# Rope halves of queries exchanged by VectorE, split softmax sums, added squares, other first and last steps

## Chip, cores and metric
The kernel runs on all 8 cores of one Trainium2 chip. The metric is the device time of the slowest core, in microseconds. Cores 2b and 2b+1 share batch b of four.

## Reference, cut to what matters
One layer of a decoder on x (4, 4096, 1024), all in float32:
```
h = h + 0.5 * swiglu(rmsnorm(h), gate1, up1, down1)        # hidden width 2816
z = rmsnorm(h) @ w_in -> c_q 256 | c_kv 128 | k_rope 64 | z_pool 512
a = causal attention, 4 heads: q = rmsnorm(c_q) @ w_q_up -> 128 + 64 (rope), k/v from rmsnorm(c_kv)
p = windowed means (2, 4, 8, 16) minus token, one linear per group
h = h + concat(a, p) @ w_out
h = h + cross-attention of rmsnorm(h) into 256 memory tokens
h = h + 0.5 * swiglu(rmsnorm(h), gate2, up2, down2)
out = rmsnorm(h)
rope: [x1 cos - x2 sin, x1 sin + x2 cos] on halves of 32
```

## The kernel before
Activations lie transposed, 128 channels to a partition group and tokens along the free dimension. A batch is split by tokens. The even core takes the first 2608 tokens as six tiles of 512, 512, 512, 512, 256 and 304 (`FIRST`); the odd core computes keys of all eight tiles of 512 (`LAST`), but queries and all that follows only for tiles 5 to 7 (464, 512 and 512 tokens), so it is a different program ("late").

`Plan` writes the order of every engine's instructions before the kernel is built. Streams of jobs (norms, the units of the FFN, downs, attention, ring loads) compete; each job has an assumed cost, and the one that can start first goes next, ties by the priorities `p_*` in `ORDER`. PSUM has 8 banks, given out by rank (`norm`, `unit`, `sc`, ...). The order is fixed on each engine; semaphores join the engines.

The FFN runs in `STEPS`: a step is a set of tiles and one of four passes over the 22 hidden blocks of 128. A unit is a gate and an up matmul group of 8 matmuls each (L1078) for one hidden block and one tile; the down groups (L1089) follow, one per 128 output channels. Gate/up weights (`d_wgu`, 512 KB after conversion to bfloat16) and down weights (`d_wd`) come by GpSimd's queue into slots; x, tables and the ring of 256 KB blocks (win_s, wo_s, xk_s, vo_s) by SP's queue. The down weights of a step are loaded once, and all its tiles use them. The last tile of the odd core is cut in two pieces of 256 columns for the last step.

A norm (`norm`): ScalarE squares each of 8 channel blocks (L1272), TensorE sums them over partitions with a matmul of ones (L1069) into one bank, ScalarE takes Ln (L1277) and Exp (L1282), VectorE multiplies (L1411). In a "paired" norm VectorE first adds two squares (L1418), so 4 matmuls do; the norms in `single` use 8.

Attention: a score job `sc` (L1181) has four matmuls, two heads with 128 channels and two heads with 64 rope rows that share the array side by side. The order of the two kinds alternates, so that of two score jobs in a row the rope parts touch. With `four=1` banks for two score jobs are taken at once; otherwise a stream asks for two at a time, and any other job that is ready can come between:
```
bs4 = (yield from self.banks.get(self.k["sc"], 4)) if two and self.k["four"] else ()
...
bs = bs4[2 * x:2 * x + 2] if bs4 else (yield from self.banks.pair(self.k["sc"]))
```
 ScalarE takes Exp (L1360), TensorE multiplies by the values (`pv`, L1191), VectorE adds the probabilities in float32 (`acc`, L1580), and `s_tail` sums them over partitions by a float32 matmul of ones (`as`, L1199), then Ln, Exp and a product on VectorE (L1586). Rope of queries: two matmul groups (`qr`, L1166; the second with the halves exchanged in the weights), each multiplied by a table (`rq1`, L1501), then an addition (`rq`, L1508). The keys' rope (L1488) takes both halves from one projection.

The first step begins with x of tile 0 in four parts on SP, one gate/up block on GpSimd and x of tile 1 behind. The program ends with the norm `fin` of each tile and its output.

## Time and profile before
| | us |
|---|---|
| median of 3 runs | 1776.43 |
| lowest | 1775.67 |
| the profiled execution | 1780.42 |
| its span, core 0 (slowest) | 1778.9 |
| TensorE busy on core 0 | 1715.1 |
| VectorE busy on core 0 | 1052.4 |

The profile is of one execution. Busy time of an engine counts each instruction from its start to its end, and matmuls overlap in it, so the step from one start to the next in the timeline is the better price. An L number is a line of the kernel before.

### The profile page before, as it was taken

The numbers are of one execution on the slowest core, as the hardware profiler recorded it, in microseconds if no ns is written. First come the engines' busy times: TensorE is split into PE (matmuls) and PEld (weight loads), VectorE is DVE, ScalarE is ACT, GpSimd is POOL, SyncE is SP. The second block draws the span as 40 slices with busy tenths as digits, with TensorE's granted clock in tenths as the row PEclk, the third lists the DMA queues.
The fourth block names the chain that finished last, engine by engine and source line by source line (L and its number), as shares of the span: only waits on it lengthen the run. The fifth ranks groups of instructions, "written<-read, shape, count | busy, mean of one in ns | idle before, by whom it ended". The sixth has DMA issues, their size and how long they took to land.

```text
span 1778.9 us, 31666 instructions; the slowest of 8 cores (1755.2 to 1778.9 us)
## 1 busy us (share of the span) xinstructions
PE 1715.1 (96%) x9310; PEld 899.4 (51%) x9483; DVE 1052.4 (59%) x2013; ACT 802.8 (45%) x1658; POOL 168.0 (9%) x321
## 2 busy tenths in 40 slices
PE   5999999999999999999999999999999998999996
PEld 2444454445455455445554445445555565555454
DVE  3574513257767576575576866466767754544456
ACT  4623232154626444454545562545636544433344
POOL 1011211000000000000010001000001120111110
PEclk9999999999999999999999999999999999999998
DMA  9499977633344334414543236443546666565554
GB/s 212 77 166 176 166 153 132 168 62 62 82 100 99 97 62 106 119 23 97 126 75 80 42 70 125 100 77 71 119 101 129 138 119 150 79 101 94 86 83 153
DMA packets 102429, 190.24 MB, mean 107 GB/s; under 512 B 26544, under 2 KB 48560, under 8 KB 101360
## 3 DMA queue, kind: packets, MB, share of 16 engines
q0 software_dynamic: 45584, 100.22, 37.1%
q1 hardware_dynamic: 56672, 87.89, 16.3%
q8 instruction: 86, 1.41, 0.3%
q14 instruction: 87, 0.71, 0.1%
HBM read 266.28 MB, written 21.74 MB: 162 GB/s over the span
## 4 chain that ended last, share of the span: by engine, by line
PE 90%; DMA 6%; issue 1%; DVE 1%; ACT 1%; POOL 0%; SPq 0%; DVEq 0%; ACTq 0%; POOLq 0%
PE ps L1078 42%; PE ps L1089 21%; PE ps L1181 5%; PE ps L1233 4%; PE ps L1219 4%; PE ps L1142 4%; PE ps L1211 3%; PE ps L1191 3%; PE ps L1069 2%; DMA arena<-w_out 1%; PE ps L1199 1%; DMA arena<-x 1%; DMA arena<-w_mkv 1%; DMA arena<-win_s 1%; DMA arena<-vo_s 1%
## 5 line engine op out<-in xcount | busy, mean ns | idle before, releaser
L1078 PE MATMUL ps<-arena 128*128 128x512 bf16 (+2 forms) x4149 | 809.0, 347 | 8.1 <-DVE arena L1411 2.6
L1078 PEld LDWEIGHTS ps<-arena 128*128 128x128 bf16 x4224 | 411.0, 98 | 366.8 <-issue 17.4
L1089 PE MATMUL ps<-arena 128*128 128x512 bf16 (+2 forms) x2058 | 413.0, 346 | 5.7 <-DMA arena<-w_out 1.2
L1448 DVE SCALAR_TENSOR_TENSOR arena<-ps,arena 128x512 f32<-128x512 f32 (+2 forms) x384 | 228.8, 608 | 158.7 <-PE ps L1089 154.7
L1089 PEld LDWEIGHTS ps<-arena 128*128 128x128 bf16 x2112 | 202.5, 98 | 178.6 <-issue 10.2
L1433 DVE TENSOR_TENSOR arena<-ps,arena 128x512 bf16<-128x512 f32 (+2 forms) x264 | 160.2, 608 | 133.6 <-PE ps L1078 114.4
L1422 DVE TENSOR_TENSOR arena<-ps,arena 128x512 f32<-128x512 f32 (+2 forms) x213 | 125.1, 588 | 174.7 <-ACT arena L1294 174.2
L1360 ACT ACTIVATE arena<-ps 128x512 bf16<-128x512 f32 (+6 forms) x316 | 131.2, 464 | 173.3 <-PE ps L1181 147.2
L1286 ACT ACTIVATE arena<-ps 128x512 f32<-128x512 f32 (+2 forms) x213 | 110.0, 517 | 188.7 <-PE ps L1078 166.4
L1272 ACT ACTIVATE arena<-arena 128x512 f32<-128x512 f32 (+5 forms) x248 | 129.7, 553 | 126.0 <-DVE arena L1418 79.2
L1411 DVE SCALAR_TENSOR_TENSOR arena<-arena 128x512 bf16<-128x512 f32 (+5 forms) x248 | 151.0, 658 | 32.6 <-ACT arena L1282 32.3
L1620 POOL DMA_DIRECT2D arena<-wgu x109 | 57.6, 528 | 928.8 <-PE ps L1078 885.1
L1294 ACT ACTIVATE arena<-arena 128x512 f32<-128x512 f32 (+2 forms) x213 | 116.8, 548 | 16.2 <-ACT arena L1290 1.1
L1290 ACT ACTIVATE arena<-arena 128x512 f32<-128x512 f32 (+2 forms) x213 | 117.2, 550 | 14.7 <-ACT arena L1286 0.4
L1580 DVE TENSOR_TENSOR arena<-arena 128x512 f32<-128x512 f32 (+5 forms) x268 | 123.6, 505 | 0.3 <-DVE arena L1580 0.2
L1181 PE MATMUL ps<-arena 128*128 128x512 bf16 (+11 forms) x627 | 109.6, 316 | 0.4 <-issue 0.2
L1219 PE MATMUL ps<-arena 128*128 128x512 bf16 (+2 forms) x380 | 76.0, 351 | 5.1 <-DMA arena<-xk_s 4.9
L1069 PE MATMUL ps<-arena 128*128 128x512 bf16 (+2 forms) x192 | 61.6, 352 | 20.0 <-ACT arena L1272 19.5
L1181 PEld LDWEIGHTS ps<-arena 64*128 64x128 bf16 (+2 forms) x632 | 43.0, 95 | 73.2 <-issue 47.0
L1233 PE MATMUL ps<-arena 128*128 128x512 bf16 (+2 forms) x379 | 74.3, 352 | 4.6 <-DMA arena<-vo_s 4.3
L1142 PE MATMUL ps<-arena 128*128 128x512 bf16 (+2 forms) x378 | 74.8, 346 | 2.2 <-DMA arena<-win_s 1.7
L1298 ACT ACTIVATE arena<-ps 128x512 bf16<-128x512 f32 x51 | 30.8, 604 | 99.7 <-PE ps L1078 99.7
(101 smaller groups left out, 1117.8 us busy)
## 6 DMA issues: line engine op xcount, KB each, us to landing
arena<-wgu POOLq DMA_DIRECT2D x110, 512.0 KB, 6.0
arena<-wdb POOLq DMA_DIRECT2D x80, 192.0 KB, 3.7
arena<-wda POOLq DMA_DIRECT2D x80, 160.0 KB, 3.7
arena<-win_s SPq DMA_DIRECT2D x48, 256.0 KB, 3.2
arena<-wo_s SPq DMA_DIRECT2D x48, 256.0 KB, 3.4
arena<-xk_s SPq DMA_DIRECT2D x48, 256.0 KB, 3.2
arena<-vo_s SPq DMA_DIRECT2D x48, 256.0 KB, 3.4
outT<-arena SPq DMA_DIRECT2D x16, 512.0 KB, 3.4
```

The lines of the kernel that those rows point to most:

```text
L1078: ins = e.matmul(ps[:, b, 0:self.fw(which, t)], lhsT=wt[:, 0 if kind == "gate" else 1, kc, :], rhs=self.ffn_in(which, t, kc), start=kc == ...
L1089: ins = e.matmul(ps[:, b, 0:N], lhsT=wt[:, (f - f0) * 128:(f - f0 + 1) * 128], rhs=self.product(si, f, t), start=f == f0, stop=f == f1 - 1)
L1142: ins = e.matmul(ps[:, b, 0:N], lhsT=wt[:, kc * 128:(kc + 1) * 128], rhs=self.UN[:, kc, part], start=kc == 0, stop=kc == 7)
L1181: ins = e.matmul(ps[0:kw, b[h], n0:n1], lhsT=self.KR[pr, ks] if rope else self.KVN[:, ks], rhs=self.QPE[pr, p, n0:n1] if rope else self.QA ...
L1219: ins = e.matmul(ps[:, b, 0:self.wq[t]], lhsT=wt[:, kc * 128:(kc + 1) * 128], rhs=self.HN[:, kc, 0:self.wq[t]], start=kc == 0, stop=kc == 7)
L1233: ins = e.matmul(ps[:, b, 0:self.wq[t]], lhsT=wt[:, kk * 128:(kk + 1) * 128], rhs=self.PX[:, kk, 0:self.wq[t]], start=kk == 0, stop=kk == 7)
L1272: e.activation(out=sq[j.slot][:, 0:N], in_=src, func=AF.Square).then_inc(S["sq"], 1)
L1360: e.activation(out=self.PT[j.slot][0:kw, n0:n1], in_=ps[0:kw, b, n0:n1], func=AF.Exp, scale=float(192.0 ** -0.5)).then_inc(S["ex"], 1)
L1411: e.scalar_tensor_tensor(out=dst, in0=src, scalar=SC[:, col:col + 1], in1=self.RSTD[j.slot][:, 0:N], op0=ALU.mult, op1=ALU.mult).then_inc( ...
L1422: e.tensor_tensor(out=self.EX[j.slot][:, 0:N], in0=ps[:, b, 0:N], in1=self.EX[j.slot][:, 0:N], op=ALU.mult).then_inc(S["m1"], 1)
L1433: e.tensor_tensor(out=self.product(si, f, t), in0=ps[:, b, 0:N], in1=silu[:, 0:N], op=ALU.mult).then_inc(S["prod"], 1)
L1448: e.scalar_tensor_tensor(out=h, in0=ps[:, b, 0:self.fw(which, t)], scalar=0.5, in1=h, op0=ALU.mult, op1=ALU.add).then_inc(S["dadd"], 1)
```

## The change
Rope of queries keeps one matmul group per pair of heads; VectorE multiplies it once by the cosines and in four parts of 32 partitions by the sines, each written to the partitions of the other half, and subtracts. The rope weights halve. The softmax sum reads the float32 sums as two bfloat16 halves: the upper 16 bits as they are, and the rest, which VectorE puts in the lower 16 bits (`lo`). Squares are added by VectorE in groups of 2, 4 or 8 (`added`, per norm), so a norm has 8 to 1 matmuls of ones; the norms of query latents too. `stick` (odd program) puts a second score job behind the first if it can start then. The even core's last tile is cut in 176 and 128 columns for the last step, the odd core's in 256, 128 and 128, and the downs of the last step go piece by piece, with their weights loaded for each. At the start three gate/up blocks wait for the second part of x, and x of tile 1 waits for the first block; a first Ln on ScalarE loads the table. All costs, delays, priorities and bank ranks of the planner are new, so the order changes throughout; a matmul job may be planned before all its operands are there (`lead`). `deep=2` (even program) loads ring blocks two ahead.
```
-PIECES = {False: {}, True: {8: (7, 0, 256), 9: (7, 256, 512)}}
-LAST_OUT = {False: (0, 1, 2, 3, 4, 5), True: (5, 6, 8, 9)}
+E5 = FIRST[5][1]
+PIECES = {False: {6: (5, 0, E5 - 128), 7: (5, E5 - 128, E5)}, True: {8: (7, 0, 256), 9: (7, 256, 384), 10: (7, 384, 512)}}
+LAST_OUT = {False: (0, 1, 2, 3, 4, 6, 7), True: (5, 6, 8, 9, 10)}
+LAST_DOWNS = {False: ((4,), (6,), (7,)), True: ((8,), (9,), (10,))}
-                  (1, (0, 1), ALL, True), (1, (2, 4), (0, 1, 2), True), (1, (3, 5), (0, 1, 2), True), (1, (2, 3), (3,), True), (1, (4, 5), (3,), True)),
+                  (1, (0, 1), ALL, True), (1, (2, 4), (0, 1, 2), True), (1, (3, 5), (0, 1, 2), True), (1, (2, 3), (3,), True), (1, (4, 6, 7), (3,), True)),
-    False: dict(norm=1, ntail=2, unit=7, down=9, prep=9, proj=3, small=0, sc=9, pv=9, tail=2, out=7, xs=9, xo=3, xsum=8,
+    False: dict(norm=1, ntail=0, unit=3, down=8, prep=2, proj=3, small=1, sc=8, pv=6, tail=2, out=1, xs=4, xo=6, xsum=5,
...
-              p_keys=3, p_q=5, p_pool=8, p_exp=5, p_acc=6, p_tail=1, p_radd=8, p_xexp=3, four=0, early_out=4,
+              p_keys=6, p_q=0, p_pool=8, p_exp=7, p_acc=6, p_tail=5, p_radd=5, p_xexp=6, four=1, early_out=4,
-              single=(('ffn1', 0), ('ffn1', 2), ('ffn1', 4), ('ffn2', 0), ('ffn2', 3), ('fin', 3), ('fin', 4), ('fin', 5), ('mix', 1), ('mix', 2), ('mix', 4), ('mix', 5), ('xat', 4), ('xat', 5)),
+              deep=2, stick=0,
+              added={('ffn1', 0): 8, ('ffn1', 1): 4, ('ffn1', 2): 8, ('ffn1', 3): 8, ('ffn1', 4): 1, ('ffn1', 5): 4, ('ffn2', 0): 4, ('ffn2', 1): 4, ('ffn2', 2): 2, ('ffn2', 3): 8, ('ffn2', 4): 4, ('ffn2', 5): 8, ('fin', 0): 4, ('fin', 1): 8, ('fin', 2): 8, ('fin', 3): 1, ('fin', 4): 4, ('fin', 6): 8, ('fin', 7): 8, ('mix', 0): 8, ('mix', 1): 8, ('mix', 2): 8, ('mix', 3): 8, ('mix', 4): 8, ('mix', 5): 8, ('qn', 0): 1, ('qn', 1): 4, ('qn', 2): 4, ('qn', 3): 4, ('qn', 4): 4, ('qn', 5): 2, ('xat', 0): 2, ('xat', 1): 8, ('xat', 2): 8, ('xat', 3): 8, ('xat', 4): 8, ('xat', 5): 2},
...
-    True: dict(norm=0, ntail=2, unit=5, down=7, prep=7, proj=4, small=6, sc=0, pv=4, tail=0, out=8, xs=5, xo=5, xsum=8,
+    True: dict(norm=8, ntail=9, unit=8, down=2, prep=3, proj=9, small=4, sc=9, pv=8, tail=0, out=6, xs=0, xo=7, xsum=7,
...
-              p_keys=1, p_q=2, p_pool=2, p_exp=4, p_acc=4, p_tail=6, p_radd=4, p_xexp=5, four=1, early_out=2,
+              p_keys=5, p_q=2, p_pool=4, p_exp=0, p_acc=2, p_tail=2, p_radd=0, p_xexp=3, four=0, early_out=2,
-              single=(('ffn1', 0), ('ffn1', 2), ('ffn1', 4), ('ffn1', 6), ('ffn2', 5), ('ffn2', 6), ('fin', 6), ('fin', 8), ('fin', 9), ('mix', 7), ('xat', 6)),
+              deep=1, stick=1,
+              added={('ffn1', 0): 2, ('ffn1', 1): 8, ('ffn1', 2): 1, ('ffn1', 3): 8, ('ffn1', 4): 8, ('ffn1', 5): 8, ('ffn1', 6): 4, ('ffn1', 7): 4, ('ffn2', 5): 8, ('ffn2', 6): 8, ('ffn2', 7): 4, ('fin', 5): 2, ('fin', 6): 2, ('fin', 8): 2, ('fin', 9): 8, ('fin', 10): 1, ('mix', 0): 8, ('mix', 1): 4, ('mix', 2): 8, ('mix', 3): 4, ('mix', 4): 4, ('mix', 5): 4, ('mix', 6): 2, ('mix', 7): 8, ('qn', 5): 8, ('qn', 6): 2, ('qn', 7): 4, ('xat', 5): 8, ('xat', 6): 4, ('xat', 7): 2},
...
-    LAT = {"pe": 0.30, "act": 0.12, "dve": 0.12, "pool": 0.15}
+    LAT = {"pe": 0.26, "act": 0.21, "dve": 0.20, "pool": 0.15}
+    LATER = {"sc": 0.17, "up": 0.34, "down": 0.31, "rsq": 0.28, "sq": 0.23, "acc": 0.26}
...
+            if self.stick and j.kind == "sc":
+                s.head = next(s.gen)
+                if s.head is not None and s.head.kind == "sc" and (self.start(s.head) or 1e9) < self.free["pe"] + 0.05:
+                    j, s.head = s.head, None
+                    self.put(j)
...
-        P.put(Job("pool", "d_wgu", (0, 0), 0, (), slot=0, sem="d_wgu0", inc=16, size=1 << 20), head=True)
-        self.wgu_at[0, 0] = 0
-        self.wgu_slots.idle.pop(0)
-        for i in range(2):
-            P.put(self.x_load(1, i), head=True)
+        for f in range(HEAD):
+            P.put(Job("pool", "d_wgu", (0, f), 0, [("x", 0, 1)], slot=f, sem="d_wgu%d" % f, inc=16, size=1 << 20, lag=LAGS[f]), head=True)
+            self.wgu_at[0, f] = f
+            self.wgu_slots.idle.pop(0)
         P.put(Job("dve", "ones", (), 0.4, ()))
+        P.put(Job("act", "warm", (), 0.1, [("ones",)], table="ln"))
...
     def s_x(self):
+        for i in range(2):
+            yield self.x_load(1, i, [("d_wgu", 0, 0)])
...
-    def paired(self, n):
-
-        return n[0] not in ("kvn", "qn", "mem") and n not in self.k["single"]
+    def added(self, n):
+
+        if n[0] in ("kvn", "mem"):
+            return 1
+        most = self.k["added"].get(n, 2)
+        return min(most, 2) if n[0] == "qn" else most
...
-        pairs = self.paired(n)
+        many = self.added(n)
         for c in range(nc):
-            if pairs and c % 2 == 0:
+            if many > 1 and c % many == 0:
...
+            if many > 1:
+                if c % many == 0:
+                    first, before = sl, got
+                    continue
+                yield Job("dve", "sqa", n + (c,), 0.064 + 0.54 * w, [before, got], slot=(first, sl))
+                got = before = ("sqa",) + n + (c,)
+                self.sq_slots.put(sl, got)
+                if c % many != many - 1:
+                    continue
+                sl = first
...
+            for g, m in itertools.product(range(len(self.downs[si])), range(8)):
                 sl, freed = yield from self.wd_slots.get()
-                self.wd_at[si, m] = sl
-                yield Job("pool", "d_wd", (si, m), 0, (), slot=sl, freed=freed, sem="d_wd%d" % sl, inc=16, size=65536 * nf)
+                self.wd_at[si, m, g] = sl
+                yield Job("pool", "d_wd", (si, m, g), 0, (), slot=sl, freed=freed, sem="d_wd%d" % sl, inc=16, size=65536 * nf)
...
+                b, bf = yield from self.banks.get(self.k["small"])
+                yield Job("pe", "qr", (t, p), 0.004 + 0.428 * w, [("app", "qn", t, 1)], bank=b, freed=bf)
                 for x in range(2):
-                    b, bf = yield from self.banks.get(self.k["small"])
-                    yield Job("pe", "qr", (t, p, x), 0.432 * w, [("app", "qn", t, 1)], bank=b, freed=bf)
-                    yield Job("dve", "rq1", (t, p, x), 0.16 + 0.54 * w, [("qr", t, p, x), ("ct" if x == 0 else "st", t)], bank=b, freed=tf)
-                    self.banks.put(b, ("rq1", t, p, x))
-                yield Job("dve", "rq", (t, p), 0.70, [("rq1", t, p, 0), ("rq1", t, p, 1)] + gone)
+                    yield Job("dve", "rq1", (t, p, x), (0.064 + 0.54 * w) * (4 if x else 1), [("qr", t, p), ("ct" if x == 0 else "st", t)], bank=b, freed=tf)
+                self.banks.put(b, ("rq1", t, p, 1))
...
+            yield Job("dve", "lo", (t, p, e), 0.064 + 0.54 * self.wq[t] / 512, [("acc", t, p, nk - 1, e)])
...
-                e.matmul(ps[:, b, 0:n1], lhsT=self.ONES32, rhs=self.ACC[h][:, 0:n1], start=True, stop=True).then_inc(S["as"], 1)
+                w.wait_ge(*D["lo", t, p, h])
+                e.matmul(ps[:, b, 0:n1], lhsT=self.ONES, rhs=self.ACCH[h][:, 0:n1, 1], start=True, stop=False)
+                e.matmul(ps[:, b, 0:n1], lhsT=self.ONES, rhs=self.ACCH[h][:, 0:n1, 0], start=False, stop=True).then_inc(S["as"], 1)
...
+                done = k[-1] % many == many - 1
+                e.tensor_tensor(out=(self.SQH if done else self.SQ)[one][:, 0:N], in0=self.SQ[one][:, 0:N], in1=self.SQ[two][:, 0:N], op=ALU.add).then_inc(S["sqa"], 1)
...
+                if x:
+                    for r in (32, 0, 96, 64):
+                        ins = e.tensor_tensor(out=self.T12[1][r ^ 32:(r ^ 32) + 32, 0:N], in0=ps[r:r + 32, b, 0:N], in1=self.ST[r:r + 32, own], op=ALU.mult)
+                    ins.then_inc(S["rq1"], 1)
+                else:
+                    e.tensor_tensor(out=self.T12[0][:, 0:N], in0=ps[:, b, 0:N], in1=self.CT[:, own], op=ALU.mult).then_inc(S["rq1"], 1)
...
+            elif kind == "lo":
+                t, p, h = k
+                w.wait_ge(*D["acc", t, p, self.nk[t] - 1, h])
+                n1 = self.wq[t]
+                e.tensor_tensor(out=self.ACCH[h][:, 0:n1, 0], in0=self.ACC[h][:, 0:n1], in1=self.ACCH[h][:, 0:n1, 1], op=ALU.subtract).then_inc(S["lo"], 1)
...
-        e.dma_start(out=self.WGU[0], in_=self.dr["wgu"][0][0]).then_inc(S["d_wgu0"], 16)
+        e.wait_ge(S["d_h0_1"], 16)
+        for f in range(HEAD):
+            e.dma_start(out=self.WGU[f], in_=self.dr["wgu"][0][f]).then_inc(S["d_wgu%d" % f], 16)
...
-    qb = np.concatenate([qa[:, :, 32:64], qa[:, :, 0:32]], axis=2)
-    wqr = np.concatenate([qa.reshape(256, 256), qb.reshape(256, 256)], axis=1)
+    wqr = qa.reshape(256, 256)
```

## Rows read from the trace of the kernel before

**Rows 1.** Spans and mean granted TensorE clock of the cores.
```profile
core 0: 1778.9 us, clock 0.994
core 1: 1755.2 us, clock 0.997
...
core 3: 1764.6 us, clock 0.994
core 4: 1770.1 us, clock 0.995
```
**Rows 2.** Busy time of the page, core 0: engines, share of the span, instructions.
```profile
PE 1715.1 (96%) x9310; PEld 899.4 (51%) x9483; DVE 1052.4 (59%) x2013; ACT 802.8 (45%) x1658; POOL 168.0 (9%) x321
```
**Rows 3.** Stretches of core 3: length, busy time by engine, granted clock, DMA share, GB/s.
```profile
50.00:1700.00 1650.00, 1633.61 (x7855) 737.78 (x7854) 967.72 (x1592) 713.85 (x1281) 185.23 (x350) 1.00 0.55 104
1350.00:1400.00 50.00, 48.31 (x245) 19.90 (x243) 43.75 (x81) 32.14 (x63) 3.69 (x7) 1.00 0.40 71
```
**Rows 4.** Waits of TensorE on core 0: us in total, times, longest.
```profile
PE ps L1219 <- DMA arena<-xk_s: 4.9, 2, 4.0
...
PE ps L1078 <- DVE arena L1422: 0.5, 1, 0.5
```
**Rows 5.** A stretch of core 0, columns as in rows 3.
```profile
1450.00:1500.00 50.00, 44.49 (x293) 29.20 (x295) 19.45 (x41) 25.27 (x59) 6.22 (x12) 0.97 0.77 174
```
**Rows 6.** Timeline of TensorE, core 0: start, us, what; a matmul of ones.
```profile
919.01 0.38 PE L1069 MATMUL ps<-arena 128*128 128x512 bf16 x1
919.23 1.89 PE L1078 MATMUL ps<-arena 128*128 128x512 bf16 x8
```
**Rows 7.** The same timeline at a float32 softmax sum.
```profile
1389.17 0.68 PE L1199 MATMUL ps<-arena 128*128 128x304 f32 x2
1389.68 0.71 PE L1089 MATMUL ps<-arena 128*128 128x256 bf16 x5
```
**Rows 8.** The same timeline at one rope group of queries.
```profile
458.25 0.59 PE L1166 MATMUL ps<-arena 128*128 128x512 bf16 x2
458.69 1.04 PE L1078 MATMUL ps<-arena 128*128 128x256 bf16 x8
```
**Rows 9.** TensorE at one score (core 0), then at two in a row (core 1).
```profile
1340.06 0.66 PE L1181 MATMUL ps<-arena 128*128 128x304 bf16 x4
1340.65 0.69 PE L1191 MATMUL ps<-arena 128*128 128x304 bf16 x4
...
1306.72 1.67 PE L1181 MATMUL ps<-arena 128*128 128x512 bf16 x8
1308.22 1.73 PE L1078 MATMUL ps<-arena 128*128 128x464 bf16 x8
```
**Rows 10.** Groups by line and shape on VectorE, core 0: busy, mean ns, idle before.
```profile
L1418 DVE TENSOR_TENSOR arena<-arena 128x512 bf16<-128x512 f32 x52 | 35.6, 686 | 12.5 <-ACT arena L1272 12.3
...
L1488 DVE TENSOR_TENSOR arena<-ps,arena 64x512 f32<-64x512 f32 x8 | 5.5, 686 | 4.6 <-PE ps L1142 4.4
```
**Rows 11.** The start on core 0: one row of the chain, then the timeline.
```profile
2.94 14.42 DMA arena<-x
...
20.99 5.39 DVE L1411 SCALAR_TENSOR_TENSOR arena<-arena 128x512 bf16<-128x512 f32 x8 [17.67 <-ACT arena L1282]
21.89 5.22 PE L1078 MATMUL ps<-arena 128*128 128x512 bf16 x8 [2.57 <-DVE arena L1411]
27.50 3.62 PE L1078 MATMUL ps<-arena 128*128 128x512 bf16 x8
```
**Rows 12.** DMA queue of GpSimd, core 0, 8 to 12 us: packets, MB, share.
```profile
q0 software_dynamic: 123, 0.48, 70.9%
```
**Rows 13.** The same queue over the whole span, from the page.
```profile
q0 software_dynamic: 45584, 100.22, 37.1%
```
**Rows 14.** The end: timeline of core 0, then of core 3.
```profile
1751.32 8.09 PE L1089 MATMUL ps<-arena 128*128 128x304 bf16 x66
...
1768.54 3.65 DVE L1411 SCALAR_TENSOR_TENSOR arena<-arena 128x304 f32<-128x304 f32 x8 [1.22 <-ACT arena L1282]
...
1739.20 10.42 PE L1089 MATMUL ps<-arena 128*128 128x256 bf16 x91 [0.57 <-DVE arena L1433]
...
1757.56 3.26 DVE L1411 SCALAR_TENSOR_TENSOR arena<-arena 128x256 f32<-128x256 f32 x8 [1.14 <-ACT arena L1282]
```

259 lines of the change are left out of this document (130 added, 129 removed).

## Prediction
> **What bounds the kernel now.** I began with the spans of the cores. Cores 0, 2, 4 and 6 run one program and need 1770 to 1779 us, cores 1, 3, 5 and 7 run another and need 1755 to 1765 us [rows 1]. The even cores set the end today, by 14 us (1778.9 against 1764.6), and a change must be priced on both programs: what one loses alone does not count once the other is longer. The busy line of the page shows TensorE at 96% of the span and VectorE at 59% [rows 2]. The stretches say the same: on core 3, from 50 to 1700 us, TensorE is busy for 1633.6 of 1650 us [rows 3], so only 16.4 us of idle time lie there. What remains idle lies at the start and at the end. So a matmul that goes away in the middle is worth its issue spacing, as long as nothing new is late, and work moved to VectorE is free while it fits beside. The waits of core 0 show what else can go: 4.9 us for blocks of xk_s, in two waits [rows 4], behind which the granted clock of that stretch is 0.97 [rows 5], that is, part of it at 1.2 and not 2.4 GHz.
>
> **The parts that take TensorE work away.** A matmul of ones over 512 squares advances the engine by 0.22 us (919.01 to 919.23) [rows 6], which is 512 columns at 2.4 GHz plus a trifle, so I count columns. By the two tables `single` and `added`, the sums of squares fall from 202 to 82 matmuls on an even core and from 170 to 86 on an odd one. Weighted by tile widths that is 51,072 and 43,864 columns less: 21.3 us even, 18.3 us odd.
> The float32 matmul of a softmax sum over 304 columns lasts 0.51 us (1389.17 to 1389.68) [rows 7], four times its 0.127 us of columns. Two bfloat16 matmuls take two times, if the new operand, every second bfloat16 of a float32 buffer, streams at full rate. No row has a strided moving operand: bound it by half rate (gain nothing) and full rate. I take full rate, since every row with adjacent elements, of two types, moves one column a cycle per pass. Full rate saves half: 4 sums a tile, 8.7 us even (2608 columns), 5.0 us odd (1488 columns).
> The Trainium skill, page SBUF — State Buffer, section "Door 1: The DMA port swizzle", has lines of 16 bytes which want at least two hits each; a step of 4 bytes hits a line four times, which speaks for full rate. By it the 5.0 us hold, and with half rate they would be 0; no run here shows it yet.
> The weight block of that group is half as large, which nothing waits for. The second rope group of a pair, two matmuls of 512, advances the engine by 0.44 us (458.25 to 458.69) [rows 8]. Two pairs a tile: 4.4 us even, 2.5 us odd.
>
> **Scores.** One score by itself (four matmuls, two of them on 64 rows side by side) takes 0.59 us at 304 columns, where three times its columns are 0.38 us; so entering and leaving the 64-row part costs 0.21 us. Two scores back to back, eight matmuls of 512 columns, take 1.50 us against 1.28 us of columns: 0.22 us for both [rows 9]. A pair thus saves 0.21 us. In the order that the code writes, even cores have 18 pairs among 158 scores, odd ones 82 among 168. On even cores `four=1` now takes four banks at once, as the odd program did before; I expect 75 pairs: 57 more, 12 us. On odd cores `four` goes to 0 and `stick=1` comes. `stick` puts the second score next only if two banks are free in that moment. With `four=0` the even program got 18 pairs; at worst the odd one falls to 20, which costs 62 x 0.21 = 13 us, at best nothing. I take the middle, a loss of 6.5 us.
>
> **VectorE.** A float32 addition of 512 takes 0.686 us [rows 10]. Added: 128 additions of squares even, 92 odd; 24 and 12 subtractions for the low half; and three more instructions at each of 12 and 6 rope steps. An instruction on 64 partitions takes as long as one on 128 (0.686 against 0.686) [rows 10], so four on 32 partitions cost four times one. Odd: (92 + 12 + 18) x 0.686 = 84 us, which brings VectorE of core 3 from 968 us in the middle [rows 3] to at most 1052 of 1650 us: 64%, and it stays beside TensorE. It costs where an answer comes late: the fullest stretch, 1350 to 1400 us, has VectorE at 43.75 of 50 us [rows 3], and one norm there brings 7 additions, 4.8 us, into its 6.2 us of room. The trace has no chain of 7 additions. Bounds: 0 us, or the excess if two norms meet there, 2 x 4.8 - 6.2 = 3.4 us, five times over, 17 us. I take 2 us odd, 3 us even.
> The Trainium skill, page VectorE: DVE Perf Modes, section "Two Vector instructions with no wait between them", says that an instruction that starts in another group of 32 partitions than the one before waits until that one has finished. That speaks against the four-part rope step: its parts then cannot overlap and each costs its whole 0.686 us, instead of the spacing of additions in a row. The sum above already uses the whole duration, so by the page it stands, and by the spacing it would be some us less on VectorE alone.
>
> **The first step.** Today the last part of the first tile lands 14.42 us after its issue, at 17.4 us, and the first gate matmul starts at 21.89 us [rows 11]. Between 8 and 12 us 70.9% of the transfer engines' time went to the queue of GpSimd, which carries one weight block there [rows 12]. The change holds that block back until the second part of x has landed and the second tile until the block has. The 4 us x 0.71 = 2.8 us go to x, and ScalarE loads its table earlier, behind the memset of ones; the last of seven additions in a row comes in instead of a sum (+0.7 us). What is next late is the held block: 0.5 MB at the queue's own pace, 3.5 us (100.22 MB in 37.1% of 1778.9 us are 152 GB/s [rows 13]), from about 12 us, so it lands at 16 us, before the norm ends at about 18.5. Two waits are added. On GpSimd all weight loads queue behind the wait for x, and the gates of the first tile wait for them; on SP the tiles 1 and 2, the memory and all later loads queue behind the wait for the block, and the norm of tile 1 waits for that, with some 17 us of matmuls of tile 0 as cover (five units of 3.45 us). Gain 3.5 us, bounds 0 (the block is late after all) and 5. The first matmuls run at 0.43 us, half speed, until 31 us [rows 11]; that only moves along.
>
> **The last step.** On core 0 the last norm's products begin at 1768.54 us and the span ends at 1778.9, while the last down matmul is over at 1759.4: 19.5 us of tail. On core 3 the last products start at 1757.56, and the downs end at 1749.6: 15.0 us of tail to the end of its span [rows 1, 14]. The last piece becomes 128 columns wide with its downs last. Eight products take 5.39 us at 512 columns [rows 11] and 3.26 at 256 [rows 14], so about 2.2 at 128. With one addition, square, sum and two functions at such widths (2 us) and the same 3 us to the landing of the output, the tail is 7 us. Against it stands the weight queue: the down weights are now loaded once per piece, 24 loads instead of 8, 0.197 MB each, 1.3 us at 152 GB/s. Seven slots are filled ahead, so 17 loads hang on freed slots: 17 x 1.3 + 3.7 us until the last has landed, 26 us after the first down. TensorE has 20.6 us (odd) and 17.8 us (even) for the same stretch. So stalls of 5 and 8 us come in. Against today's order, in which the downs of both pieces alternate at the end, I get 2 us gained odd and 6 us even; bounds -5 and +9.
>
> **Order and prefetch.** All costs of the planner change, so every queue is written anew. From the rows this cannot be followed; it can give back at most the 16.4 us of idle time [rows 3], or add as much. I take 5 us gained on odd cores, 6 us on even ones, where `deep=2` fetches ring blocks two ahead: the waits of [rows 4] and the slow clock behind them. These loads move ahead on SP's queue past other transfers alone.
>
> **The sum.** Odd, from core 3: 1764.6 - 18.3 - 5.0 - 2.5 + 6.5 + 2 - 3.5 - 2 - 5 = 1736.8 us. Even, from core 0: 1778.9 - 21.3 - 8.7 - 4.4 - 12 + 3 - 3.5 - 6 - 6 = 1720.0 us. The odd cores become the slowest. The profiled execution took 1780.42 us for a span of 1778.9, so 1.5 us lie around it: 1738.3 us. That execution is 4 us above the median of 1776.43, but by waits of core 0, which no longer counts, so I take nothing off: 1738 us, 2.2% less.
>
> **Rivals.** (a) The odd order keeps its pairs and closes more gaps: 6.5 us back, and 6 us more of the 16.4: 1725 us. For it: the odd waits are short and spread; against: `four=0`.
> (b) VectorE is late in full stretches: the upper bound of 17 us in place of 2: 1753 us. For it: 43.75 of 50 us; against: the longest such wait in the middle is 0.5 us today [rows 4].
> (c) The last step stalls on its weights on even cores and they stay last: the 6 us become -9, the pairs don't come: 1778.9 - 34.4 + 3 - 3.5 + 9 - 4 = 1749, with 1.5: 1750 us.
> (d) The change doesn't do what it says for scores: odd cores lose nearly all pairs: 1738 + 6.5 = 1745 us.
> (e) Slower than before: the additions sit on the path of each norm, VectorE serves the norms behind products, and TensorE waits for all that is added. If all 84 us are exposed, 1736.8 - 2 + 84 + 1.5 = 1820 us. It decides once more than 40 us, half of them, are exposed. Against it: TensorE has work of other tiles beside nearly every norm.
>
> **How the numbers follow.** Forecast 0.48, (a) 0.22, (b) 0.14, (c) 0.06, (d) 0.07, (e) 0.03. The likeliest is 1738 us. The range 1718 to 1758 takes in (a) to (d) and the bounds of the start, the end and the order; it leaves out (e) and about a tenth at the edges. A measurement of this kernel can tell about 2% from no change; that bound is 1741 us. Below it lie (a) and most of the forecast: 0.59 faster, 0.39 within 2%, 0.02 slower by more.
>
> **What the profile after would show.** Line of the ones-matmul: 82 and 86 in place of 202 and 170. The softmax sum: bfloat16, two matmuls of about 0.21 us at 512. Scores in groups of eight on even cores, fewer of them on odd ones. VectorE 60 to 66% busy. First gate at 18 to 19 us. The tail behind the last down about 7 us, with waits on wdb ahead of it. Odd cores longer than even ones. I am wrong if the middle has new waits of TensorE on VectorE of more than some us in all, if the odd cores keep all their pairs, or if the last loads hold the end.

## The result, and the profile after

The changed kernel takes 1793.27 us (median; 1776.43 before). The ratio is 1.0089, with a 95% interval of 1.0077 to 1.0102: it is slower by 0.9%, where I had forecast 1738 us, 2.2% less. In some executions the cores of one die run at a lower clock and take longer; the ratios and intervals here leave these out. Spans and granted clocks of the cores, to be held against [rows 1]:
```profile
core 0: 1778.0 us, clock 0.985
core 1: 1791.4 us, clock 0.990
...
core 3: 1775.8 us, clock 0.993
core 4: 1782.4 us, clock 0.987
core 5: 1786.8 us, clock 0.990
```
The busy line of the page, now of core 1; [rows 2] is of core 0, which runs the other program:
```profile
PE 1712.9 (96%) x8402; PEld 781.8 (44%) x8402; DVE 1093.9 (61%) x1849; ACT 769.5 (43%) x1422; POOL 205.0 (11%) x391
```
Before the change core 1 had 1714.7 us of TensorE and 1024.6 us of VectorE, so its TensorE is about as busy as it was in us, though its work became less. On core 0 TensorE went from 1715.1 to 1691.6 us. Two stretches of core 3 (length, busy time of PE, PEld, DVE, ACT and POOL, granted clock, DMA share, GB/s), against [rows 3]:
```profile
50.00:1700.00 1650.00, 1618.16 (x7759) 726.36 (x7758) 1023.35 (x1689) 708.70 (x1275) 184.54 (x349) 1.00 0.54 104
1350.00:1400.00 50.00, 49.48 (x246) 20.75 (x245) 42.21 (x78) 29.44 (x57) 4.38 (x9) 1.00 0.52 89
```
From 50 to 1700 us TensorE now idles 31.8 us instead of 16.4. VectorE has 56 us more to do there, and in the stretch that I feared it is not fuller than before.

To see where the time went, I cut each span at two matmuls: the first gate, and the first gate of the last step, found by counting the gate and up matmuls from the end (192 of them before, 288 with a third piece). Medians of the four cores of a program, in us:
```
                  until first gate   middle    last step to the end
odd  before            22.3          1680.7         59.2
odd  after             22.3          1695.8         67.6
even before            21.4          1673.4         77.3
even after             19.1          1662.6         98.2
```
So odd cores, which are now the slowest, lose 15.1 us in the middle and 8.4 in the last step. Even cores lose 20.9 in the last step and win 10.8 in the middle, where my terms had promised 49. (Work can move over such a cut, so the parts are less sure than the whole.)

What grows in the middle of odd cores are waits for transfers: from 50 to 1700 us TensorE waits for them 24 to 29 us, against 7 to 11 before, and for VectorE 4 to 5 us, against 2 to 4. The longest waits of TensorE on core 5 (total, times, longest) from 50 to 1700 us, first before the change:
```profile
PE ps L1116 <- DMA arena<-w_mkv: 4.3, 3, 2.3
PE ps L1142 <- DMA arena<-win_s: 2.2, 1, 2.2
```
and after it:
```profile
PE ps L1249 <- DMA arena<-xk_s: 9.3, 1, 9.3
PE ps L1118 <- DMA arena<-wda: 8.8, 4, 3.7
PE ps L1106 <- DMA arena<-wgu: 5.2, 4, 2.8
PE ps L1145 <- DMA arena<-w_mkv: 2.7, 2, 1.9
PE ps L1152 <- DMA arena<-w_mqT: 2.1, 2, 1.1
PE ps L1106 <- DVE arena L1443: 1.6, 4, 0.7
```
Behind the longest wait, 24 matmuls of 512 columns take 6.95 us, where they take 5.34 us at the full clock. The stretch of core 5 around it, columns as above, has a granted clock of 0.90, that is, part of it at 1.2 and not 2.4 GHz:
```profile
1500.00:1550.00 50.00, 40.69 (x182) 18.03 (x180) 25.89 (x42) 19.34 (x35) 5.82 (x11) 0.90 0.88 201
```
The end of core 0 (start, us, what, and in brackets the idle time before it and what ended it), against [rows 14]:
```profile
1725.42 0.82 PE L1118 MATMUL ps<-arena 128*128 128x256 bf16 x6
...
1742.33 0.97 PE L1118 MATMUL ps<-arena 128*128 128x176 bf16 x6 [1.63 <-DMA arena<-wdb]
1744.60 1.04 PE L1118 MATMUL ps<-arena 128*128 128x176 bf16 x6 [1.30 <-DMA arena<-wdb]
...
1758.92 0.31 PE L1097 MATMUL ps<-arena 128*128 128x176 bf16 x1 [7.98 <-DVE arena L1452]
1759.15 3.36 PE L1118 MATMUL ps<-arena 128*128 128x128 bf16 x30
1767.42 0.26 PE L1097 MATMUL ps<-arena 128*128 128x128 bf16 x1 [4.92 <-DVE arena L1452]
```
Downs wait for their weights one by one, and then TensorE waits twice for a chain of seven additions. From 1750 us on the granted clock of this core is 0.56, nearly all at 1.2 GHz. The first chain on VectorE, with eight products of another norm ahead of it:
```profile
1752.11 3.32 DVE L1443 SCALAR_TENSOR_TENSOR arena<-arena 128x256 f32<-128x256 f32 x8 [0.98 <-ACT arena L1315]
1755.35 0.33 DVE L1452 TENSOR_TENSOR arena<-arena 128x176 f32<-128x176 f32 x1
1755.85 0.34 DVE L1452 TENSOR_TENSOR arena<-arena 128x176 f32<-128x176 f32 x1 [0.17 <-DVE arena L1452]
```
Each addition needs the one before it and starts 0.51 us after it: its own 0.34 us, and 0.17 us in which VectorE waits for its own result.

### The profile page after: what moved, and what is told of

Read it like the earlier page. It is cut to its first block, busy times and chain, and to the rows that moved or that the text cites. A ratio compares the mean times of both kernels' runs of the same rounds, so it can differ in the third digit from the quotient of the medians.

```text
span 1791.4 us, 28524 instructions; the slowest of 8 cores (1775.8 to 1791.4 us)
## 1 busy us (share of the span) xinstructions
PE 1712.9 (96%) x8402; PEld 781.8 (44%) x8402; DVE 1093.9 (61%) x1849; ACT 769.5 (43%) x1422; POOL 205.0 (11%) x391
## 4 chain that ended last, share of the span: by engine, by line
PE 79%; DMA 12%; DVE 3%; issue 3%; ACT 1%; POOL 0%; SPq 0%; DVEq 0%; ACTq 0%; POOLq 0%
PE ps L1106 38%; PE ps L1118 19%; PE ps L1210 6%; PE ps L1220 4%; PE ps L1171 3%; PE ps L1249 2%; PE ps L1263 2%; PE ps L1241 2%; DMA arena<-wgu 2%; DMA arena<-x 2%; DMA arena<-w_in 2%; DMA arena<-wdb 1%; DVE arena L1443 1%; DMA arena<-wda 1%; DMA arena<-pos 1%
## 5 line engine op out<-in xcount | busy, mean ns | idle before, releaser
L1106 PE MATMUL ps<-arena 128*128 128x512 bf16 (+3 forms) x4064 | 868.4, 370 | 11.0 <-DMA arena<-wgu 4.9
L1118 PE MATMUL ps<-arena 128*128 128x512 bf16 (+3 forms) x2032 | 435.8, 369 | 17.0 <-DMA arena<-wda 8.0
L1482 DVE SCALAR_TENSOR_TENSOR arena<-ps,arena 128x512 f32<-128x512 f32 (+3 forms) x368 | 237.6, 660 | 147.2 <-PE ps L1118 146.2
L1467 DVE TENSOR_TENSOR arena<-ps,arena 128x512 bf16<-128x512 f32 (+3 forms) x254 | 166.8, 659 | 225.2 <-PE ps L1106 201.1
L1393 ACT ACTIVATE arena<-ps 128x512 bf16<-128x512 f32 (+3 forms) x336 | 167.4, 567 | 79.5 <-PE ps L1210 73.4
L1305 ACT ACTIVATE arena<-arena 128x512 f32<-128x512 f32 (+6 forms) x224 | 123.7, 579 | 178.4 <-DVE arena L1452 116.1
L1619 DVE TENSOR_TENSOR arena<-arena 128x512 f32<-128x512 f32 (+4 forms) x312 | 179.2, 639 | 0.1
L1456 DVE TENSOR_TENSOR arena<-ps,arena 128x512 f32<-128x512 f32 (+3 forms) x142 | 89.7, 634 | 122.0 <-ACT arena L1327 121.7
L1443 DVE SCALAR_TENSOR_TENSOR arena<-arena 128x512 bf16<-128x512 f32 (+6 forms) x224 | 141.3, 691 | 20.4 <-ACT arena L1315 20.4
L1210 PE MATMUL ps<-arena 128*128 128x512 bf16 (+7 forms) x672 | 139.4, 366 | 0.1
L1668 POOL DMA_DIRECT2D arena<-wdb x112 | 59.2, 528 | 281.7 <-PE ps L1118 277.0
L1323 ACT ACTIVATE arena<-arena 128x512 f32<-128x512 f32 (+3 forms) x142 | 83.5, 588 | 10.6
L1327 ACT ACTIVATE arena<-arena 128x512 f32<-128x512 f32 (+3 forms) x142 | 83.2, 586 | 10.6 <-ACT arena L1323 0.4
```

The costliest lines, as they stand in the source:

```text
L1106: ins = e.matmul(ps[:, b, 0:self.fw(which, t)], lhsT=wt[:, 0 if kind == "gate" else 1, kc, :], rhs=self.ffn_in(which, t, kc), start=kc == ...
L1118: ins = e.matmul(ps[:, b, 0:N], lhsT=wt[:, (f - f0) * 128:(f - f0 + 1) * 128], rhs=self.product(si, f, t), start=f == f0, stop=f == f1 - 1)
L1210: ins = e.matmul(ps[0:kw, b[h], n0:n1], lhsT=self.KR[pr, ks] if rope else self.KVN[:, ks], rhs=self.QPE[pr, p, n0:n1] if rope else self.QA ...
L1305: e.activation(out=sq[j.slot][:, 0:N], in_=src, func=AF.Square).then_inc(S["sq"], 1)
L1393: e.activation(out=self.PT[j.slot][0:kw, n0:n1], in_=ps[0:kw, b, n0:n1], func=AF.Exp, scale=float(192.0 ** -0.5)).then_inc(S["ex"], 1)
L1443: e.scalar_tensor_tensor(out=dst, in0=src, scalar=SC[:, col:col + 1], in1=self.RSTD[j.slot][:, 0:N], op0=ALU.mult, op1=ALU.mult).then_inc( ...
```

## The experiments

Two theories stood at first. T1: the last step in pieces cost the gain. T2: the newly written order of the queues cost it, all through the span. The first four runs were to tell them apart.

**The last step as before.**
```
-PIECES = {False: {6: ..., 7: ...}, True: {8: (7, 0, 256), 9: (7, 256, 384), 10: (7, 384, 512)}}
-LAST_DOWNS = {False: ((4,), (6,), (7,)), True: ((8,), (9,), (10,))}
+PIECES = {False: {}, True: {8: (7, 0, 256), 9: (7, 256, 512)}}
+LAST_DOWNS = {False: ((4, 5),), True: ((8, 9),)}
```


> The changed kernel with the last step as it was before: on even cores the downs of tiles 4 and 5 alternate, on odd ones those of two halves of tile 7 (256 columns each), every down weight is loaded once, and no tile 5 piece exists. Theory T1 (the last step in pieces is what cost the gain: its 24 small weight loads, the fall of the granted clock between them and the long norm of the last piece): in the changed kernel the idle beyond the columns in the last 90 us is some 12 us more on odd cores and 23 us more on even ones than before, of which the shorter tail gives back some. Then the spans fall by 8 to 15 us on both programs, to about 1775 odd and 1765 even: ratio to the kernel before 0.995 to 1.003. Theory T2 (the newly written order is what cost it, all through the span): the end moves the time by less than 4 us either way, ratio 1.006 to 1.011. My prediction had it that the old end is worse by 2 us on odd cores and 6 us on even ones: ratio 1.010 to 1.012.

Measured: 1.0053 (1.0029 to 1.0077), below the changed kernel. Even cores: the last step falls from 98.2 to 83.6 us, T1's part. Odd cores: 67.6 to 65.1 only, and they set the time (1783 to 1787). The old end doesn't get its old 59.2 back. The last norm on 256 columns now has a chain of seven additions, which the kernel before did without; TensorE on core 3:
```profile
1777.21 0.37 PE L1097 MATMUL ps<-arena 128*128 128x256 bf16 x1 [8.50 <-DVE arena L1452]
```
The products of the last two norms there start 8.8 us apart, against 4.4 us before (at 1753.16 and 1757.56). That the chain makes the difference is read from the trace; no run took it out of this end.

**Pieces, but each down weight loaded once.**
```
-LAST_DOWNS = {False: ((4,), (6,), (7,)), True: ((8,), (9,), (10,))}
+LAST_DOWNS = {False: ((4, 6, 7),), True: ((8, 9, 10),)}
```


> The changed kernel with its pieces, but the downs of all pieces share one load of each down weight (one group in place of three), so that 8 loads stand where 24 stood; the downs of the pieces alternate again. T1 in the form that the loads are the cost: the waits for wdb in the last 60 us go, the clock stays high there, and the last norm waits for downs that alternate: 4 to 10 us less than the changed kernel, ratio 1.003 to 1.007. If it is the chain of squares and additions behind the last pieces that costs, nothing is won: 1.008 to 1.012. T2: no change either, 1.007 to 1.011, and the idle at 50 to 250 us and near 1150 and 1500 us of the odd cores stays as it is.

Measured: 1.0101 (1.0051 to 1.0152), no gain on odd cores (last step 68.5 us). On even ones the last step gives 6 us (92.6), and the middle takes 4 of them back. The waits for wdb did go, but waits for the additions took their place; TensorE on core 3 from 1700 us to the end, first in the changed kernel:
```profile
PE ps L1118 <- DMA arena<-wdb: 5.2, 4, 2.0
PE ps L1097 <- DVE arena L1452: 3.3, 1, 3.3
```
and with one load:
```profile
PE ps L1097 <- DVE arena L1452: 10.4, 5, 7.6
```
So fewer loads alone win nothing here.

**Two parts alone, order written anew.** The kernel before, with the softmax sum and the rope part of the diff. The jobs of these two parts bring their new assumed costs with them, so the planner's order changes for two reasons.

> The kernel before with two parts of the change alone: the split of the softmax sum into two bfloat16 matmuls, and the rope halves exchanged by VectorE. Its planner, costs, priorities, first and last step are those of before; but as jobs fall away, the planner writes another order. By the columns alone: 13.1 us less on even cores, 7.5 us on odd ones, so 1765.8 and 1757: ratio 0.992 to 0.995. T2 in its strong form (the order of before is a lucky one among many, and any new order that the same priorities write gives back tens of us): slower than before, ratio 1.005 to 1.03, on even cores above all.

Measured: 1.0255 (1.0211 to 1.0300). 13.1 and 7.5 us of columns less made the middle 44 us longer on even cores (1717.1) and 24 us longer on odd ones (1705.0). T2 in its strong form fits this run, though the four multiplies of the rope part, tested below, are in it too.

**All parts, the planner of before.**

> All functional parts of the change (softmax sum, rope, additions by the new table, first step, last step in pieces), but with the planner of before: its costs, latencies, transfer model and priorities, four=0 on even and 1 on odd cores, one ring block ahead. By T1 it still has the cost of the end and stands at 1785 to 1800. By T2 with the new costs of the planner as the cause (they promise results earlier than they come): the waits at 50 to 250, 1150 and 1500 us of odd cores go, 15 us less than the changed kernel: 1775 to 1782, ratio 1.000 to 1.003. By T2 in the strong form, where each order must be searched for afresh: slower than the changed kernel, 1810 to 1840, ratio 1.02 to 1.035.

Measured: 1.0360 (1.0332 to 1.0389), the strong form again; the middle of even cores is 1720.4 us. The costs of the jobs that changed (squares, their sums, the softmax sum, rope) are the new ones here as well. It is not enough to keep the rest of the planner and its priorities.

The next runs keep an order and change only what stands in it.

**Same two parts, same order.** After planning, the subtraction is put in behind the last addition and the second rope group taken out:
```
+            i = [x.name for x in dve].index(("acc", t, p, self.nk[t] - 1, e))
+            dve.insert(i + 1, lo)
...
+        pe[:] = [j for j in pe if not (j.kind == "qr" and j.key[2] == 1)]
```


> The kernel before with the same two parts as in the run of sums and rope alone (softmax sum in two bfloat16 matmuls, rope halves exchanged by VectorE), but in the order of before: each queue keeps its order, the subtraction of the low half stands right behind the last addition of its sum, and the second rope group is left out. Theory T2 (the parts are worth their columns, and it is the newly written order that eats them): even cores 13.1 us less, odd cores 7.5 us less, so 1766 and 1757, ratio 0.992 to 0.995, against 1.0255 for the same parts in an order that the planner wrote anew. The rival (the parts themselves cost: the stride-2 operand streams at half rate, or VectorE's added work is exposed): at least 4 us of the 13 missing, ratio 0.995 to 1.01.

Measured: 1.0066 (1.0045 to 1.0087). I expected 0.992 to 0.995, so T2 alone falls: with the order kept, the parts cost 12 us where they should have given 9 to 14. The order has its share all the same: the same two parts took 1.9%, 34 us, more in the order written anew. The waits of TensorE on core 3 name the place, line 1539, the four multiplies of a quarter of the lanes:
```profile
PE ps L1217 <- DVE arena L1539: 10.8, 3, 4.3
```
At one of them, TensorE (two scores, first the matmuls on 128 channels, then those on 64 rope rows) and then VectorE:
```profile
1335.41 0.92 PE L1217 MATMUL ps<-arena 128*128 128x512 bf16 x4
1340.62 1.58 PE L1217 MATMUL ps<-arena 64*128 64x512 bf16 x4 [4.29 <-DVE arena L1539]
```
```profile
1334.56 1.89 DVE L1621 TENSOR_TENSOR arena<-arena 128x512 f32<-128x512 f32 x3
...
1337.68 2.79 DVE L1539 TENSOR_TENSOR arena<-ps,arena 32x512 f32<-32x512 f32 x4
```
Three additions in a row advance by 0.60 us each, the four quarter multiplies by 0.70, their whole length. The scores wait for the rotated queries, which stand behind these 2.8 us and whatever VectorE has ahead of them. This is theory T3 in what follows: the four multiplies are what costs.

**The ring block ahead of the stores.** The changed kernel in its own order, with four jobs moved on odd cores' SyncE queue:
```
+            at = [j.name for j in sp].index(("out", 0, 0))
+            sp[at:at + 8] = sp[at + 4:at + 8] + sp[at:at + 4]
```


> The changed kernel in its own order, but on odd cores the first four blocks of xk_s of tile 7 stand on SyncE's queue ahead of the four stores of the first output, and not behind them; their slots are free some 40 us earlier. If that one order of the queue is the cause of the wait of 8.3 to 9.3 us near 1520 us of all odd cores, it goes, and odd spans fall by 9 us, to about 1776, below or level with the even ones (1778 to 1782): ratio 1.002 to 1.005. If the transfer engines are too full there at all, it becomes smaller by less than half, and the ratio is 1.006 to 1.010.

Measured: 1.0054 (1.0038 to 1.0069). The wait of 8.3 to 9.3 us for xk_s is gone from all odd cores; the next four blocks, which now stand behind the stores, cost 1.5 to 3.4 us a little later. In all TensorE waits for transfers 7 to 9 us less, and the middle of odd cores falls by 10.6 us, from 1695.8 to 1685.2. The granted clock is higher too; core 3 in the changed kernel, then here:
```profile
1500.00:1550.00 50.00, 41.17 (x185) 18.25 (x183) 22.09 (x35) 17.38 (x30) 5.29 (x10) 0.93 0.78 191
```
```profile
1500.00:1550.00 50.00, 48.47 (x225) 21.67 (x224) 28.35 (x45) 19.90 (x35) 6.34 (x12) 1.00 0.84 195
```
The kernel gains less, 6 us, because even cores (1772 to 1787) now end last in most executions. The cause of this wait is shown: four loads stood behind four stores that waited for products of a norm.

**Short additions.**
```
                 done = k[-1] % many == many - 1
+                N = N if done else 8
```


> The changed kernel in its own order, in which every addition of squares but the last of a chain covers 8 columns in place of the whole width (their sums are left out of the result). That takes most of the added work from VectorE, 115 of 152 additions on odd cores and about as many on even ones, and keeps every matmul and every wait. Rival (e) and (b) of the prediction (additions on the path): tens of us less, ratio below 0.995. Theory T2: only the places where a chain stands before waiting matmuls win, at the start (seven additions in a row, 0.5 to 4 us) and in the last norms of even cores (up to 10 us); odd cores, which set the time, win 1 to 5 us: ratio 1.005 to 1.009.

The run leaves out most of what is added, but every addition stays in its place. Measured: 1.0067 (1.0044 to 1.0089), 4 us below the changed kernel, with intervals that still touch. The middle of odd cores falls by 4 us, the last step of even ones by 3, while their middle grows by as much. The width of the additions is thus worth little. Their number is not tested by this: in the last step of core 0 such a short addition still starts 0.34 us or more after the one before, against 0.51. What speaks against rivals (b) and (e) of the prediction is that TensorE waits for VectorE only 4 to 5 us in the middle of odd cores.

**More squares added, same order.** On top of the kernel with both parts in the order of before, two sums of two squares are added once more ahead of the matmul.

> As the run with the parts in the order of before, and more of the added squares: where a norm adds two squares by two before, two such sums are now added once more, so that it takes 2 matmuls of ones in place of 4: 32 fewer on even cores, 28 on odd ones, 6.3 and 5.9 us of columns, for 32 and 28 more additions on VectorE. T2: these too are worth their columns in a kept order: 6 us below the run without them, 1760 even, 1751 odd, ratio 0.989 to 0.992. If chains of additions are what costs: 0.993 or above.

Measured: 1.0086 (1.0065 to 1.0108), 3.5 us above the run without them in place of 6 us below. In an order not made for them, these additions cost more than their matmuls gave. The kernel has one buffer for the waiting sum, so some of them also wait for one another; the run doesn't separate the two.

**Only the softmax sum, same order.**

> The kernel before with one part of the change alone, in its own order: the softmax sum as two bfloat16 matmuls over every second element, with the subtraction of the low half on VectorE behind the last addition. The two rope groups stay. Theory T3, formed after the run in the same order (it is the four multiplies of a quarter of the lanes each, 2.6 to 2.8 us in a row on VectorE, that stand between the rope group and the scores and cost more than their matmuls give): without them the sums are worth their columns, 8.7 us on even cores, 5.0 on odd ones, ratio 0.993 to 0.998. Rival T4 (the subtraction on the path or a stride-2 operand at half rate costs as much): ratio 1.000 to 1.007.

Measured: 0.9980 (0.9970 to 0.9991), at the upper edge of what T3 expected: 3.5 us less than before. The middles fall by 3.9 us (even) and 2.7 us (odd), about half of 8.7 and 5.0. What takes the other half is not shown; the matmuls themselves run at full rate (see below), which speaks for the subtraction on VectorE.

**Both parts, same order, one multiply.**
```
-                    for r in (32, 0, 96, 64):
-                        ins = e.tensor_tensor(out=self.T12[1][r ^ 32:(r ^ 32) + 32, 0:N], ...)
+                    ins = e.tensor_tensor(out=self.T12[1][:, 0:N], in0=ps[:, b, 0:N], ...)
```


> As the run with both parts in the order of before, but the four multiplies of 32 lanes are one multiply of 128 lanes: the exchange of the halves is left out of the result, everything else stands. T3: the waits on that line (10.8 us on odd cores, 10 us on even ones) and the slow clock behind them go: 20 us below the run with four multiplies, ratio 0.991 to 0.996. Rival (the missing time is elsewhere, in the order's luck or in the subtraction): ratio 1.000 to 1.007.

Measured: 0.9947 (0.9933 to 0.9962). The kernel leaves out the exchange of the halves. Against the same kernel with four multiplies (1.0066) that is 1.2%, 21 us: the middle is 25.6 us shorter on even cores and 15.1 us on odd ones. T3 is shown: in the kept order the three further instructions of each rope step cost 21 us. Against the run with the softmax sum alone (0.9980), the rope part with four multiplies is a loss of 15 us, and with one a gain of 6 us.

**One multiply in the changed kernel.** The same edit.

> The changed kernel in its own order with one multiply of 128 lanes in place of the four of 32 (the exchange of halves is left out). Its order was written for the long step, and no wait of TensorE on that line stands in its list. If the order hides it well: 0 to 2 us, ratio 1.007 to 1.010. If the long step costs in the changed kernel too, by what it delays behind it on VectorE: 5 us or more, ratio 1.006 or less.

Measured: 1.0079 (1.0062 to 1.0096), 1.8 us below the changed kernel, which is within the intervals. Its order was written with the long step in mind and hides it, all but 2 us at most.

**The two mended places together.** The edit of the SyncE queue, and the last step of even cores as before.

> The changed kernel with the two places mended that runs have shown: on odd cores the first blocks of xk_s of tile 7 ahead of the stores of the first output (worth 9 us of wait), on even cores the last step as before, with pairs of squares in the norm of tile 5 (there the pieces cost 14 us of the last step). Even cores about 1766, odd cores 1775 to 1780: ratio 0.999 to 1.003. If the odd cores keep 1783, 1.003 to 1.006.

Measured: 1.0057 (1.0027 to 1.0088), in my second range, not the first. Even cores end mostly at 1763 to 1770, odd ones mostly at 1770 to 1783. Each place gives what it should, and it is still not faster than before: the middle of odd cores, 1686 us, is 5 us longer than before, though odd cores have 25 us of columns less in all.

**The transfer model.** The changed kernel, with only this part of its planner put back:
```
-            took = j.size / (335e3 if j.eng == "pool" or t < 330.0 else 400e3)
-            fin = begin + took + shared + 0.6 + j.lag
+                self.dma_of[j.eng] = max(self.dma_of[j.eng], t) + j.size / 300e3
+                fin = self.dma_of[j.eng] + 2.2
```


> The changed kernel with one piece of its planner put back: how long it takes a transfer to land (before: after 330 us a block behind its queue at 300 GB/s and 2.2 us; changed: 335 and 400 GB/s, 0.6 us and 1.3 us). All else of the planner is that of the change, and it writes another order. If the waits of TensorE on transfers in the middle of odd cores (about 29 us on core 5 against 11 before) come from that optimism: they fall to 15 us or less, odd cores 10 us less or more, ratio 1.000 to 1.005 unless even cores hold the end (1782). If each new order has its own holes, whatever the model: waits move to other places and the ratio lies anywhere from 1.005 to 1.03.

Measured: 1.0187 (1.0168 to 1.0206), the second branch. From 50 to 1700 us odd cores wait less for transfers, 8 to 18 us for 24 to 29, and far more for VectorE, 21 to 26 us for 4 to 5. On core 3 the waits for wda and w_mkv are gone, and these head the list:
```profile
PE ps L1248 <- DMA arena<-xk_s: 8.5, 1, 8.5
PE ps L1105 <- DMA arena<-wgu: 7.7, 3, 3.6
PE ps L1227 <- DVE arena L1623: 6.8, 2, 3.7
```
So the planner's optimism about transfers has a part in the waits for them, but taking it away doesn't give the time back: an order changed by this one model has holes elsewhere.

**All parts, an order searched for them.** The planner, first and last step of before with the functional parts and the new assumed costs of their jobs; priorities, groups, the table of added squares and how far ring blocks are loaded ahead (`deep`) varied at random, and kept where the planner's own end came earlier, on each program.

> All parts that take work off TensorE (sums of squares by a new table: 122 and 92 matmuls of ones in place of 202 and 170, the softmax sum, one rope group with four multiplies), with the first step, the last step, the costs and the transfer model of before, and with priorities, groups and table searched anew for this set of jobs. Columns less: 27.2 us even, 23.6 us odd. If the parts can be had in a fitting order, most of it shows: 12 to 25 us less than before, ratio 0.986 to 0.993. If the four multiplies and the chains of additions cost what they give in any order: 0.998 or above.

Measured: 0.9909 (0.9892 to 0.9927), 1758.63 us: faster than both kernels. The middle is 1650 us on even cores (23 less) and 1671 on odd ones (9.5 less).

**The control: the parts of before, searched alike.**

> The control: the kernel before with none of the parts (only its table `single`, priorities and groups changed), in an order searched with about the effort of the run e15_new_order. Columns less: 1.8 us even, 3.4 us odd. If the gain of e15_new_order is the parts': 0 to 5 us, ratio 0.997 to 1.000. If it is the search that finds a better order for any set of jobs: 0.990 to 0.994.

Measured: 0.9999 (0.9987 to 1.0010). The search alone gives nothing in the time of the kernel. It does shorten the middle of even cores, by 7 us, but the first gate of odd cores comes 7 us later (29.4 us). The control differs from the run before by more than the parts: it has the old assumed costs of their jobs, and its odd cores load ring blocks one ahead, not two. So the gain is that of the parts with an order fitted to them, and what those two settings add is not separated. Each search is also a single one.

**No rope part, searched alike.**

> The softmax sums and a searched table of added squares (122 and 92 matmuls of ones), two rope groups as before, in an order searched with the same effort. Columns less: 22.1 us even, 21.4 us odd. If the rope part is a loss in any order, this is faster than e15_new_order (0.9909): 0.984 to 0.989. If a fitting order hides its four multiplies, the two are level: 0.989 to 0.993.

Measured: 0.9899 (0.9883 to 0.9914), level with the run that has it. In a fitting order the rope part shows no worth, either way, as far as one search for each can tell.

**The longer search.**

> As e15_new_order, all parts, with the search of priorities, groups and table of added squares carried on about twice as long; the table now keeps 117 matmuls of ones on even cores and 128 on odd ones. Columns less: 27.7 us even, 16.3 us odd, 7.3 us of columns more than e15_new_order on odd cores, for 36 additions fewer. If holes of the order count more than columns: 2 to 6 us below it, ratio 0.986 to 0.990. If columns count: 1 to 7 us above it, 0.991 to 0.995.

Two executions took 1752.4 and 1754.6 us, too few for a ratio. The same kernel again:

> The same kernel as e18_longer_search once more, since no ratio came out of its runs. Two undisturbed executions there took 1752.4 and 1754.6 us, against 1758.6 for e15_new_order: ratio 0.986 to 0.989, though 7.3 us of columns more stand on odd cores. If those two were chance: 0.990 to 0.993.

Measured: 0.9876 (0.9858 to 0.9895), 1752.97 us, the best version, 2.2% below the changed kernel. Its cores, against [rows 1]:
```profile
core 0: 1738.9 us, clock 0.996
core 1: 1746.2 us, clock 0.995
...
core 3: 1751.3 us, clock 0.993
```
It keeps 128 matmuls of ones on odd cores, 42 more than the change and 36 more than the first order searched for all parts (1758.63 us), and is faster than that: 1751 to 1756 us against 1757 to 1763.

## Why the prediction was wrong, point by point

**The work taken off TensorE** was counted rightly but for a slip: the records show 82 and 86 matmuls of ones, but on odd cores their widths make 42,864 columns less, 17.9 us, and not 43,864 and 18.3. The softmax sum runs at full rate, two matmuls 0.22 to 0.23 us apart at 512 columns on core 0, with L1228 and L1229 in place of the float32 one of [rows 7]:
```profile
507.19 0.39 PE L1228 MATMUL ps<-arena 128*128 128x512 bf16 x1
507.42 0.39 PE L1229 MATMUL ps<-arena 128*128 128x512 bf16 x1
507.64 1.25 PE L1220 MATMUL ps<-arena 128*128 128x512 bf16 x8
```
By the rule of the Trainium skill, page SBUF — State Buffer, section "Door 1: The DMA port swizzle", a step of 4 bytes still hits each line of 16 bytes often enough; the trace agrees.

**Scores.** TensorE runs 76 pairs of scores on even cores (75 forecast) and 54 on odd ones, between my ends of 20 and 82: 28 fewer than before, x 0.21 = 5.9 us, for the 6.5 that I took.

**VectorE** was sized rightly as a total (1023 us of 1650 on core 3, at most 1052 forecast) and wrongly as a mechanism. I asked whether the engine is full, not who stands behind the new instructions. In the order of before, three more multiplies between the rope group and the scores cost 21 us; I had allowed 2 and 3 us for everything. In the changed kernel the order hides them (1.8 us), and the width of the additions costs some 4 us; both are at the edge of what the intervals can tell. That the four multiplies each take their whole time was right: 2.79 us for four. By the rule of the Trainium skill, page VectorE: DVE Perf Modes, section "Two Vector instructions with no wait between them", an instruction in another group of 32 partitions waits for the one before; the trace agrees, 0.70 us each against 0.60 for additions in a row.

**The first step** gave even cores 2.3 us of the 3.5 (19.1 for 21.4 us) and odd ones nothing. I had read the start on core 0 alone. There ScalarE waits for x, and x came sooner: its first square starts at 8.36 us, against 11.15 before. On odd cores x is not what it waits for. ScalarE's first instruction, the load of its table, starts at 9.6 to 11.7 us after the change and started at 11.6 to 13.2 before it, with no wait for x in either; what holds it until then is not shown. Behind that, the first norm of odd cores adds two squares at a time, and TensorE sees four sums 1.4 to 1.5 us apart on core 1:
```profile
16.68 0.59 PE L1097 MATMUL ps<-arena 128*128 128x512 bf16 x1 [0.82 <-DVE arena L1452]
18.20 0.58 PE L1097 MATMUL ps<-arena 128*128 128x512 bf16 x1 [0.93 <-DVE arena L1452]
19.72 0.59 PE L1097 MATMUL ps<-arena 128*128 128x512 bf16 x1 [0.93 <-DVE arena L1452]
22.85 8.56 PE L1106 MATMUL ps<-arena 128*128 128x512 bf16 x16 [2.55 <-DVE arena L1443]
```
I had carried both the wait for x and the seven additions of even cores over to odd ones.

**The last step** failed in sign: 8.4 us lost on odd cores for 2 gained, 20.9 on even ones for 6 gained. The tail behind the last down is 8.4 us on core 1, near the 7 that I gave. The stalls on wdb came out about as priced: 4.7 to 6.5 us on odd cores and 6.5 to 9.4 on even ones, for my 5 and 8. What the sum put at nothing is what stands beside them. Norms of the pieces wait for each other's products and additions on VectorE (7.98 and 4.92 us on core 0, 3.3 us on odd cores), and the granted clock falls to 0.56 on core 0 from 1750 us on and to 0.80 on core 1. The piece-wise end itself costs 14.6 us on even cores and 2.5 on odd ones.

**Order and prefetch is the step that failed.** I took 5 and 6 us gained and bounded it by the 16.4 us of idle time [rows 3], both ways. Without this term my sum had the middle at 17 us less on odd cores and 43 less on even ones; measured were 15 more and 11 less, 32 us worse on both. The idle time of the old order bounds what closing its gaps can win. It doesn't bound what a new order can lose: the runs with a rewritten order lay between 32 us less, work taken away included, and 47 us more in the middle of even cores. Of the 32 us on odd cores, 10.6 are the ring blocks behind the stores, some 4 the additions and 2 the four multiplies, of which my sum already had 2. Some 18 us remain, for which the list has short waits for wda, wgu and w_mkv. Transfers as a whole hold TensorE some 18 us longer than before, about half of that for the ring blocks, so these short waits and a slower clock behind them can't be shown to make up the rest; no run removed them without rewriting the order.

**The rivals.** None had this result. (c) had the place on even cores, but not the odd ones that came last all the same. (e), the rival on the slower side, asked for 40 us of exposed additions; in the middle of odd cores TensorE waits 4 to 5 us for all of VectorE. A rival that said "the new order has holes of its own" was missing, and it had the most weight.

## What to carry to other kernels

Where queues are written by a planner whose priorities were fitted to a set of jobs, removing work is not a local edit: price the parts in the kept order first, then fit the order again, with a control that gets the same search, and every other setting alike, without the parts. An instruction added to an engine that is 60% busy is free only if nobody waits for what it delays; look for the consumer of its result, and at chains of dependent instructions, before the busy share. A queue is served in order: one store that waits for a late result holds every load behind it.
